# Order of weight loads around shifted copies, and of VectorE and ScalarE work in attention and the last LayerNorm

**Profile.** How to read it: one execution, slowest core, us unless ns; L and a number is a source line. 1 busy time by engine, 2 the same in 40 slices (tenths; PEclk the granted TensorE clock), 3 DMA queues, 4 the chain that set the end, 5 groups by cost and what they waited for, 6 DMA issues and landing times.

```text
span 2470.9 us, 33277 instructions; the slowest of 8 cores (2464.2 to 2470.9 us)
## 1 busy us (share of the span) xinstructions
PE 2346.4 (95%) x13113; PEld 1207.2 (49%) x13256; DVE 711.1 (29%) x1358; ACT 417.1 (17%) x1033; POOL 181.4 (7%) x311
## 2 busy tenths in 40 slices
PE   6999999999999999989787799999999999999996
PEld 3665466545654565444444345444444444444442
DVE  0111211121112111677664347342200221121137
ACT  0000000000000001536454327000000000000022
POOL 2000000000000000000021210100000001000000
PEclk9999999999999999999998899999999999999998
DMA  9984047414742276053344390764066317524622
GB/s 141 181 161 82 13 75 115 69 24 67 114 69 34 44 109 105 1 145 64 63 89 92 78 199 7 145 114 101 10 112 112 58 18 130 94 41 68 116 62 113
DMA packets 51129, 212.15 MB, mean 86 GB/s; under 512 B 5792, under 2 KB 8864, under 8 KB 42912
## 3 DMA queue, kind: packets, MB, share of 16 engines
q0 software_dynamic: 38448, 165.30, 41.3%
q1 hardware_dynamic: 12528, 44.70, 5.7%
HBM read 360.51 MB, written 14.75 MB: 152 GB/s over the span
## 4 chain that ended last, share of the span: by engine, by line
PE 82%; DMA 6%; DVE 4%; ACT 4%; issue 3%; POOL 1%; SPq 0%; DVEq 0%; ACTq 0%; POOLq 0%
PE ps L336 51%; PE ps L352 21%; PE ps L548 4%; DMA scr<-hch 3%; DMA H<-scr 2%; PE ps L419 1%; DMA xb<-xT 1%; ACT junk L628 1%; PE ps L505 1%; PE ps L514 1%; ACT xb L637 1%; ACT e L679 1%; DVE r L1085 1%; DVE stt L918 1%; DVE r L807 1%
## 5 line engine op out<-in xcount | busy, mean ns | idle before, releaser
L336 PE MATMUL ps<-xb,wring 128*128 128x384 bf16 x4096 | 666.3, 326 | 0.9 <-ACT sil L619 0.9
L336 PE MATMUL ps<-M,wring 128*128 128x512 bf16 x2759 | 605.6, 379 | 3.0
L336 PEld LDWEIGHTS ps<-xb,wring 128*128 128x128 bf16 x4096 | 400.7, 98 | 266.2 <-issue 1.2
L352 PE MATMUL ps<-dring,hT 128*128 128x512 bf16 x2265 | 497.0, 379 | 2.5
L790 DVE TENSOR_TENSOR hT<-sil,ps 128x384 bf16<-128x384 f32 (+1 forms) x220 | 133.6, 608 | 1135.4 <-PE ps L336 1096.9
L336 PEld LDWEIGHTS ps<-M,wring 128*128 128x128 bf16 x2816 | 275.4, 98 | 331.8
L619 ACT ACTIVATE sil<-ps 128x384 f32<-128x384 f32 (+1 forms) x220 | 117.1, 533 | 1642.6 <-PE ps L336 1642.5
L352 PEld LDWEIGHTS ps<-dring,hT 128*128 128x128 bf16 x2312 | 226.2, 98 | 272.5
L807 DVE SCALAR_TENSOR_TENSOR r<-ps,r 128x512 f32<-128x512 f32 x272 | 186.1, 690 | 371.7 <-PE ps L352 370.5
L352 PE MATMUL ps<-dlast,hT 128*128 128x512 bf16 x664 | 146.6, 379 | 0.8
L514 PE MATMUL ps<-xb,wring 128*128 128x352 bf16 x768 | 122.7, 319 | 0.0
(11 more groups left out here) (123 smaller groups left out, 1058.8 us busy)
## 6 DMA issues: line engine op xcount, KB each, us to landing
wring<-w1g POOLq DMA_DIRECT2D x44, 512.0 KB, 6.4
wring<-w1u POOLq DMA_DIRECT2D x44, 512.0 KB, 7.6
wring<-w2g POOLq DMA_DIRECT2D x44, 512.0 KB, 6.6
wring<-w2u POOLq DMA_DIRECT2D x44, 512.0 KB, 6.8
wring<-win POOLq DMA_DIRECT2D x26, 512.0 KB, 7.2
dring<-w1d POOLq DMA_DIRECT2D x8, 1408.0 KB, 17.1
dring<-w2d POOLq DMA_DIRECT2D x8, 1408.0 KB, 16.0
r<-xr SPq DMA_DIRECT2D x9, 1024.0 KB, 10.3
```

The lines of the kernel that those rows point to most:

```text
L336: i = e.matmul(bank[b][:, 0:n], w[:, k, :], xsrc[F.f][:, k, t0:t0 + n], start=(k == 0), stop=(k == KC - 1))
L352: i = e.matmul(bank[b][:, :], hT[F.f][:, c, col:col + 128], w[:, c, :], start=(c == 0), stop=(c == nb - 1))
```

**Timings so far.**

| what | value |
|---|---|
| median of 3 runs | 2472.81 us (lowest 2472.68) |
| the profiled execution's own time | 2471.95 us |
| its span, slowest core | 2470.9 us |
| TensorE busy | 2346.4 us, 95% of the span |
| VectorE, ScalarE, GpSimd busy | 711.1, 417.1, 181.4 us |
| 1212 to 1242 us (mixer): TensorE busy, granted clock | 25.61 of 30 us, 0.89 |
| 1272 to 1305 us (mixer): TensorE busy, granted clock | 20.78 of 33 us, 0.88 |
| 1450 to 1500 us (output projection): TensorE busy, granted clock | 49.74 of 50 us, 1.00 |
| TensorE's last matmul | runs to 2446.8 us |

**Task.**

```python
x = layer_norm(ALPHA * x + 0.5 * swiglu_ffn(x, w_gate1, w_up1, w_down1), g1, b1)
u = x @ w_in + b_in
q, k, v, conv_in = split(u)                  # 16 q heads, 2 kv heads of 64; 2 x 1024 conv columns
attn_out = sliding_window_attention(q, k, v, sinks)   # 128-query blocks, window 128, softmax with sinks
a, gate = split(conv_in)
h = depthwise_conv31(a * sigmoid(gate)) + dw_b        # causal, 1024 channels
conv_out = silu(layer_norm(h))
mixed = concatenate([attn_out, conv_out]) @ w_out + b_out
x = layer_norm(ALPHA * x + mixed, g2, b2)
x = layer_norm(ALPHA * x + 0.5 * swiglu_ffn(x, w_gate2, w_up2, w_down2), g3, b3)
```

**Patch.** It has five parts. (1) GpSimd issues the loads of chunk c+1 after its work on `(c, 0)`, once the shifted copies of chunk c-1 have landed (`h4_in`); before, it issued those of chunk c+2 after `(c, 2)`. (2) Loads of the output projection's weights move: units 0 and 1 from `(4, 0)` to `(3, 1)`, units 2 and 3 from `(7, 1)` to `(7, 0)` with a wait for copies of chunk 6, unit 4 ahead of one squares addition. (3) ScalarE does the two PSUM copies of an attention iteration ahead of the exponentials. (4) VectorE masks the scores of block it+3 ahead of the maxima of block it+2. (5) In the last LayerNorm the statistics of tile t-1 are split: the sums after the first quarter of tile t, the reciprocal root and the first product after the second, the last product after the third.

```diff
 # ScalarE
             def attn_iter(it):
-                if 0 <= it + 2 < NB:
-                    softmax(it + 2)
                 if 0 <= it + 1 < NB:
...
+                if 0 <= it + 2 < NB:
+                    softmax(it + 2)
 # VectorE
             def tile_stats(f, t, after):
+                tile_sums(f, t, after)
+                tile_rstd(f, t)
+
+            def tile_sums(f, t, after):
...
+            def tile_rstd(f, t):
+
                 DVE.wait_ge(root, (f, t))
...
             def attn_iter(it):
+                t = it + 3
+                if 0 <= t < NB:
...
+                        k = e.scalar_tensor_tensor(
+                            s_t[t % 2][:, 2 * half:2 * half + 2, :], bank[4 + half][:, :].rearrange("p (h k) -> p h k", h=2), 0.125,
+                            msk[:, mcol:mcol + 256].unsqueeze(1).to_broadcast([128, 2, 256]), ALU.mult, ALU.add)
+                    sc_ok.by(k, t)
                 t = it + 2
...
-                t = it + 3
-                if 0 <= t < NB:
...
-                    sc_ok.by(k, t)
...
                 for q in range(4):
                     add_down(FFN2, 3, q, t)
                     if t > 1 and q == 0:
+                        tile_sums(3, t - 1, (down, (2, 3, 3, t - 1)))
+                    if t > 1 and q == 1:
+                        tile_rstd(3, t - 1)
                         last_mean(t - 1, D)
-                    if t > 1 and q == 1:
+                    if t > 1 and q == 2:
                         last_root(t - 1, D)
-                tile_stats(3, t, (down, (2, 3, 3, t)))
+            tile_stats(3, 8, (down, (2, 3, 3, 8)))
             last_mean(8, YS)
             last_root(8, YS)
 # GpSimd
-                    if g == 2 and c <= 5:
-                        load(("cg", c + 2)); load(("ca", c + 2))
-                    if (c, g) == (4, 0):
+                    if g == 0 and 1 <= c <= 6:
+                        POOL.wait_ge(h4_in[(c - 1) % 2], (c - 1, 1))
+                        load(("cg", c + 1)); load(("ca", c + 1))
+                    if (c, g) == (3, 1):
                         POOL.wait_ge(res_v, (1, 4, 1))
                         load_out(0); load_out(1)
-                    if (c, g) == (7, 1):
-                        POOL.wait_ge(mm, ("o", NB - 1))
+                    if (c, g) == (7, 0):
+                        POOL.wait_ge(ex, ("p", NB - 1))
+                        POOL.wait_ge(h4_in[0], (6, 0))
                         load_out(2); load_out(3)
+            POOL.wait_ge(mm, ("o", NB - 1))
+            POOL.wait_ge(h4_in[0], (6, 1))
+            load_out(4)
             conv_square(6, 1)
             POOL.wait_ge(h4_in[1], (7, 1))
-            load_out(4); load_out(5)
+            load_out(5)
```

More of the change, by code:

```diff
@@ L910, in attn_iter @@
             def attn_iter(it):
+                t = it + 3
+                if 0 <= t < NB:
+                    b, i = task(t)
+                    mcol = 0 if i == 1 else 256
+                    DVE.wait_ge(mm, ("s", t))
+                    if t >= 2:
+                        DVE.wait_ge(ex, ("p", t - 2))
+                        DVE.wait_ge(sm, ("max", t - 2))
+                    for half in range(2):
+                        k = e.scalar_tensor_tensor(
+                            s_t[t % 2][:, 2 * half:2 * half + 2, :], bank[4 + half][:, :].rearrange("p (h k) -> p h k", h=2), 0.125,
+                            msk[:, mcol:mcol + 256].unsqueeze(1).to_broadcast([128, 2, 256]), ALU.mult, ALU.add)
+                    sc_ok.by(k, t)
                 t = it + 2
```

**Forecast.** The prediction took TensorE to bound the kernel, except in the mixer and at the end, where the change acts. Its terms for copies, clock and end summed as 2472.8 - 31 - 8 - 8 = 2426 us, range 2412 to 2446.

**Effect.** The edit saved 1.2% of the run time.

| | before | changed |
|---|---|---|
| median of the slowest core | 2472.74 us | 2440.94 us |
| ratio of the times | 1 | 0.9877, 95% interval 0.9858 to 0.9897 |
| profiled execution, slowest core | 2470.9 us (core 2) | 2439.9 us (core 5) |

The kernel became 31.8 us faster, 1.2%.

What follows compares the result with a forecast made beforehand.

Steps and rivals of the forecast that it cites:

- Copies, counted 31 us: In the mixer, 31 of TensorE's 35.1 us of waits for the shifted copies would go, with loads held until copies land.
- The worry that loads of output weights at `(3, 1)` meet a store: In the mixer, output weight loads issued at (3, 1) may still meet one chunk's store; no separate size given.
- Clock, counted 8 us: In the mixer, TensorE ran at half clock for some microseconds behind each copy wait; 8 us of that would come back.
- Attention, counted 0: In attention, the two reorderings save and push back about 1 us each; the 15.9 us of transpose waits stay; net 0.
- The end, counted 8 us: At the end, VectorE's tile would cost about 8.8 us instead of 10.26, shrinking its 12 us lag by 8 us.
- the way to the other side: Attention chain adds 1.5 us to each of 32 iterations and GpSimd delays the gates, eating all 47 us: 2474 us.

**Why the prediction was right in direction and 15 us too low.**

I forecast 2426 us (2412 to 2446) and the kernel took 2440.9. The main cause of the gain is the one that I named: the weight loads, held back until the shifted copies of a chunk have landed, no longer slow the store of that chunk. The reads of the copies are issued 2.7 us after the store instead of 9.7, and TensorE's waits for them fell from 31.9 to 3.2 us in the mean of the cores. With the order of the loads alone put back, of the chunks' and the output's weights together, the kernel took 2465.3 to 2466.6 us against 2440.9, and the mean of the cores was 26.7 us longer: of the gain of 31.6 us in that mean, 4.9 us were left. The loads of the output's weights had a share in it, which no run separates: of the 35.1 us of waits on one core before, 10.8 stand behind a store that met both kinds of loads and 7.5 behind a store that met only those of the output.

- **Copies, counted 31 us: 28.7.** Right. The 35.1 us that I started from were a core with many such waits; the cores' mean was 31.9.
- **The worry that loads of output weights at `(3, 1)` meet a store** did not come true: no wait follows them. The one wait left, 4.1 us on the slowest core, stands behind a store beside the output loads at `(7, 0)`, which I had not named.
- **Clock, counted 8 us: 5.2.** The mechanism held and the size was too large, because waits in the attention part kept interrupting TensorE: the granted clock of the mixer rose from 0.92 to 0.94, while the kernel with the maxima put back ahead of the masks, which has 16.7 us of attention waits instead of 37.1, had 0.97.
- **Attention, counted 0: 11.3 us more of waits.** This is the step that failed. I said that the waits for the transposes would "change their releaser rather than vanish" and set the net to nothing; the two reorderings in fact nearly cancel in time (with both orders put back the kernel took 2437.0 us, against 2440.9), but as two large effects, not as two small ones of 1 us. Copies ahead of exponentials save 24 us, since a transposed block no longer waits behind the next block's exponentials. Masks ahead of maxima cost 25 us: with the maxima first again and everything else as changed, the kernel took 2416.1 us. I had seen that the masks push the maxima back by their 1.3 us, and took the score banks that come free 1.3 us earlier as its equal. They are not: among the chunks the earlier banks save 7.3 us of waits before the scores, and the later maxima add 19.2 us before the transposes (core 0). Nor had I seen that the masks themselves wait for the exponentials of two blocks before, as there are two score buffers. In the projection stretch that puts masks, maxima and exponentials in one loop of 5.3 us, where TensorE's iteration needs 4.7 us, and costs 8.3 us. The other 6 us of added waits came with the shorter chunks alone, as they also appear with the old attention order; I had named that risk and priced it at nothing.
- **The end, counted 8 us: 8.7.** Right. With the statistics split, VectorE's cost per tile fell from 10.26 to 8.7 to 9.0 us, near the 8.8 that I worked out, and with the split alone put back the end took 24.0 to 24.8 us again instead of 15.3.

Sum of the measured terms: -28.7 + 11.3 - 5.2 - 8.7 = -31.3 us, against 31.6 in the mean of the cores. The mechanism that I gave as the way to the other side, 1.5 us more in each of 32 iterations, was the right place at too high a price. It would have been 48 us; masks ahead cost 25.8 us, 0.8 in each iteration, where their companion is missing (with masks ahead and exponentials still ahead of the copies the cores took 2460.8 us in the mean, against 2435.0 with neither reordering), and the copies' new place gave as much back. That the whole came out inside my range was luck as far as attention goes: it rests on this near balance of two effects that I had not sized.

The Trainium skill, PSUM — Partial Sum Buffer, section "Engine vs sequencer instructions", says that the queues of ScalarE, VectorE and GpSimd are strictly first in, first out. By that rule an instruction that waits for a buffer holds up all that stand behind it, ready or not, and the trace agrees: in the changed kernel VectorE idles 1.32 us at the masks for the exponentials while maxima that need nothing from them stand behind.

**What to carry to other kernels.**

When a transfer on the critical path and a bulk load are triggered by the same event, hold the load until the transfer has landed, if it is still early enough for its use: here that was worth 27 us. It has a price: in the faster kernel with the maxima first, TensorE waited 3.0 us for weights. Before an operation is moved ahead of another on an in-order engine, ask what its own buffer waits for: if that is the product of the thing it is moved ahead of, the move closes a loop, and the loop's length must be laid beside the bounding engine's own time per turn. Where the engine comes late anyway, whatever is moved ahead is added to the wait of what stands behind it. Reorderings made together should be priced one by one; two of the five here were worth -24 and +25 us, and their sum hid both.

**What the runs showed of the hardware.**

A pair of cores can run below the others for a part of the kernel while the rest of its die is undisturbed. In a run of the kernel with the maxima first again, cores 4 and 5 had a granted clock of 0.81 from 1110 to 1170 us, between the two levels of 1.2 and 2.4 GHz; core 0 had 1.00 there with the same work. On core 4 the clock fell between 1080 and 1085 us (0.87, then 0.81), after 4.95 us of TensorE work in the 5 us before and 5.00 in these; cores 0 and 6 had 5.00 us of work from 1080 to 1085 us too and stayed at 1.00. Those two cores took 2429.3 and 2424.5 us, the other six 2408.3 to 2415.8. On another chip no core of this kernel showed it, but in the kernel with the statistics in one piece core 3 had 0.81 from 1110 to 1170 us there, and took 2460.4 us where core 0 took 2446.5. What sets it off stays open.
